# Banded attention: the matmuls that spread a head pair's inverse sums, moved from behind the last transposes to the end of the turn

### Which function is being tuned?

```python
def banded_attention(q, k, v, half_window, slopes, dist_scale, sink=None):
    ...
    s = jnp.einsum('nbqhgd,nbkhd->nbhgqk', qb, kw,
                   preferred_element_type=jnp.float32) * (dh ** -0.5) + bias
    s = jnp.where(mask[None, :, None, None], s, NEG)
    m = s.max(axis=-1)
    ...
    p = jnp.exp(s - m[..., None])
    l = p.sum(axis=-1)
    if sink is not None:
        l = l + jnp.exp(sk - m)
    o = jnp.einsum('nbhgqk,nbkhd->nbqhgd', p, vw.astype(jnp.float32))
    o = o / jnp.moveaxis(l, -1, 2)[..., None]
```

### What does the change do?

The 16 matmuls, with the two waits ahead of them, leave `pt` for a function of their own, called at the end of the turn, after the dense steps that are left and after `pv`. The instructions of all other engines, and what they wait for, stay as they are.

```diff
                         ins = pe.transpose(PS[:, 3 + hh, c * P:c * P + P], win_p(p, hh)[:, 1 + c * P:1 + c * P + P], ident)
                     ins.then_inc(wa.pt, 1)
+            def sums_spread(p):
+
                 if p % QT == QT - 1:
                     pe.wait_ge(wa.r, p // QT + 1)
                     pe.wait_ge(wa.pc[0], win_copied(p) - 1)
@@ -1801,6 +1803,8 @@
                     next(x)
                 if p >= 3:
                     pv(p - 3)
+                if 2 <= p < WIN_PAIRS + 2:
+                    sums_spread(p - 2)
```

### Where does the old version spend its time?

One profiled execution on the slowest core, in us unless ns is written; L12 is line 12 of the kernel. 1 busy time (PEld: TensorE's weight loads), 2 busy tenths in 40 slices (PEclk: granted clock), 3 DMA queues, 4 the chain that ended last, 5 costly groups with the idle time before them and its releaser, 6 DMA issues.

```text
span 2758.8 us, 35513 instructions
## 1 busy us (share of the span) xinstructions
PE 2633.1 (95%) x14709; PEld 2105.2 (76%) x14709; DVE 1130.6 (41%) x1967; ACT 691.1 (25%) x1354; POOL 1307.9 (47%) x544
## 2 busy tenths in 40 slices
PE   6998999999999989999999899899999999999998
PEld 5877667888888765678888766688888787788887
DVE  3244264666641432646666524412222234322224
ACT  4244343111122444531111233310001333300101
POOL 3543024665565420255555462356656431465562
PEclk8999899999999998999999999999999999999999
DMA  6321023555433210135554210222232220122321
GB/s 204 101 59 47 16 62 109 163 188 187 147 95 89 58 44 16 62 122 168 183 183 138 80 62 32 76 101 92 91 106 91 77 62 31 62 92 97 101 91 61
DMA packets 221949, 265.36 MB, mean 96 GB/s; under 512 B 19200, under 2 KB 196952, under 8 KB 221688
## 3 DMA queue, kind: packets, MB, share of 16 engines
q1 hardware_dynamic: 219432, 256.84, 29.0%
q10 hardware_dynamic: 2384, 6.62, 0.7%
HBM read 258.72 MB, written 4.72 MB: 95 GB/s over the span
## 4 chain that ended last, share of the span: by engine, by line
PE 66%; DVE 2%; ACT 2%; issue 0%; POOL 0%; PEldq 0%; PEld 0%; DVEq 0%; ACTq 0%
PE PS L946 8%; PE PS L950 7%; PE PS L949 7%; PE PS L914 4%; PE PS L919 4%; PE PS L918 4%; PE PS L1632 2%; PE PS L1636 2%; PE PS L1635 2%; PE PS L1910 1%; PE PS L1963 1%; PE PS L930 1%; PE PS L1786 1%; PE PS L1755 1%; PE PS L933 1%; PE PS L934 1%
## 5 line engine op out<-in xcount | busy, mean ns | idle before, releaser
L826 POOL TENSOR_SCALAR WH<-RAW 128x2048 fp32r<-128x2048 f32 x178 | 340.9, 1915 | 1202.0 <-issue 1011.4
L828 POOL TENSOR_TENSOR WL<-RAW,WH 128x2048 fp32r<-128x2048 f32 x178 | 821.4, 4615 | 14.9
L946 PE MATMUL PS<-Hh,WL 128*128 128x512 f32 x1152 | 448.6, 389 | 0.0
L949 PE MATMUL PS<-Hl,WH 128*128 128x512 f32 x1152 | 448.2, 389 | 0.0
L950 PE MATMUL PS<-Hh,WH 128*128 128x512 f32 x1152 | 448.2, 389 | 0.0
L2539 DVE SCALAR_TENSOR_TENSOR X<-PS,X 128x512 f32<-128x512 f32 x304 | 208.9, 689 | 229.4 <-PE PS L1636 137.1
L950 PEld LDWEIGHTS PS<-Hh,WH 128*128 128x128 f32 x1152 | 216.3, 188 | 45.0
L946 PEld LDWEIGHTS PS<-Hh,WL 128*128 128x128 f32 x1152 | 216.3, 188 | 45.0 <-issue 0.4
L949 PEld LDWEIGHTS PS<-Hl,WH 128*128 128x128 f32 x1152 | 216.3, 188 | 44.8
L2895 DVE TENSOR_TENSOR PS<-SQ,PS 128x512 f32<-128x512 f32 x44 | 30.6, 696 | 436.8 <-PE PS L950 436.8
L1632 PE MATMUL PS<-U,WL 128*128 128x512 f32 x512 | 202.8, 396 | 3.6 <-DVE X L2539 3.6
(11 more groups left out here) (505 smaller groups left out, 4808.1 us busy)
## 6 DMA issues: line engine op xcount, KB each, us to landing
RAW<-in_w_ff SPq DMA_DIRECT2D x64, 1024.0 KB, 5.2
PROJ<-in_ada_w SPq DMA_DIRECT2D x48, 1024.0 KB, 8.3
RAW<-in_ffn_w_in SPq DMA_DIRECT2D x44, 1024.0 KB, 5.1
RAW<-in_ffn_w_out SPq DMA_DIRECT2D x22, 1024.0 KB, 4.9
RAW<-in_w_in SPq DMA_DIRECT2D x20, 1024.0 KB, 5.4
RAW<-in_w_out SPq DMA_DIRECT2D x8, 1024.0 KB, 5.0
RAW<-in_a_w_in SPq DMA_DIRECT2D x6, 1024.0 KB, 4.9
RAW<-in_b_w_in SPq DMA_DIRECT2D x12, 512.0 KB, 4.7
```

The source lines that it names most:

```text
L826: pool.tensor_scalar(WH[b][:, :], RAW[b][:, :], 1.0, 1.0, ALU.mult, ALU.mult).then_inc(s.split_hi, 1)
L828: pool.tensor_tensor(WL[b][:, :], RAW[b][:, :], WH[b][:, :].bitcast(F32), ALU.subtract).then_inc(s.split_done, 1)
L946: ins = mm(bank, WL[b][:, col:col + P], Hh[:, k, :], start=k == 0, stop=False)
L949: mm(bank, WH[b][:, col:col + P], Hl[:, k, :], start=False, stop=False)
```

### How long did it take before?

| | |
|---|---|
| median of 3 runs | 2761.33 us (2750.06 to 2763.71) |
| the profiled execution, time / span | 2760.54 us / 2758.8 us |
| TensorE matmul busy | 2633.1 us, 95% |
| ScalarE busy | 691.1 us, 25% |
| VectorE busy | 1130.6 us, 41% |
| GpSimd busy | 1307.9 us, 47% |

### Did it help?

Run time stayed within half a per cent, down by 0.33%.

| | before | after |
|---|---|---|
| median of 22 runs | 2756.55 us (2750.06 to 2763.71) | 2750.07 us (2737.14 to 2754.1) |
| ratio of after to before, 95% interval | | 0.9967 [0.9959, 0.9976] |
| span of the profiled execution | 2758.8 us | 2746.4 us |
| the banded stage, first scores to the first matmul behind the last turn | 147.28 us | 136.55 us |

The account below looks back on a forecast made before the run. The prediction took TensorE to bound the kernel where the change acts; removing eight waits on ScalarE's copy, 8.3 us, gave 2761.3 - 8.3 = 2753.0 us, with 2745 to 2761 us as the range.

Parts of the forecast that it names:

- TensorE bounds the stage: Banded stage: TensorE busy 95.83 of 103 us, ScalarE 42.77, VectorE 47.55; TensorE's idle time mostly waits for ScalarE's copy.
- the cover would be long enough: Between transposes and spread: over 2 us of TensorE's work, against a copy that ended 1.0 us after the transposes.
- the wait would not come back: Next tile's transposes into bank 3: the spread's 0.60 us copy should end about a microsecond before the bank is needed.
- The dearest way to the other side: ScalarE late with exponentials or bank: 1.2 us eight times, less 8.3 us, about 2763 us; slower by over 0.5%: chance 0.03.
- The wait should be gone in all eight places: Before the spread's 16 matmuls: TensorE's eight waits for ScalarE's copy of bank 3, 8.3 us together, all vanish.
- The sum, 8.3 us: Whole kernel: the eight removed waits alone, 2761.3 - 8.3 = 2753.0 us, a gain of 0.3%.
- the gain of one place: At one spread in the banded stage: TensorE's wait for ScalarE's copy of bank 3, 1.14 us in the example.

### Why was the prediction right, and what its sum missed?

The main cause is the wait that the change took away. Two words first: a turn is TensorE's work from one tile's scores to the next tile's, and the form of a stationary tile is its rows by its columns. After the transposes of a head pair's last tile, TensorE stood still for 1.14 us, in seven places, until ScalarE had copied the transposes out of PSUM bank 3, which the 16 small matmuls of the spread also write; ScalarE had the exponentials of the tile in front to finish first. With the matmuls moved, TensorE waits there for nothing. Each of the seven turns takes 5.24 us instead of 6.81 us, and the stage with the banded attention 136.55 us instead of 147.28 us. The cause shows without any move on TensorE: with ScalarE's copy alone put ahead of the exponentials, the wait fell by 0.79 us and the turn by 0.80 us.

- The prediction said that TensorE bounds the stage and stands idle there mostly for ScalarE's copy. That was right. The wait was read from the row that names the releaser, and its length is what came back when it was shortened.
- That the cover would be long enough was right in seven places, with room to spare. The prediction counted one or two dense steps (three matmuls each) and the product with the values, over 2 us; all seven places have two dense steps, and the spread begins 1.02 us after the copy's end. The dense steps suffice: with the spread behind them and ahead of the values the turn takes the same 5.24 us.
- That the wait would not come back was right for the seven places. The spread's own copy ends 0.94 us before the next transposes into the bank; the forecast was about a microsecond. The dearest way to the other side, ScalarE late with the exponentials eight times over, did not occur: the one wait on an exponential stayed one wait of 1.2 us.
- "The wait should be gone in all eight places", worth 8.3 us together, fails at the eighth, which the prediction took to be like the others. The last spread waited only 0.35 us before and has no dense step to move behind. Moved behind a part of the values, it comes later, and the first matmul behind the last turn waits 0.46 us for the copy of the spread. From the last scores to the stage's end the time went from 8.91 to 9.02 us.
- The sum, 8.3 us, was too small for the stage, which gave 10.73 us. The mis-sized term is the gain of one place: it was taken as the wait alone, 1.14 us, and measured 6.81 - 5.24 = 1.57 us, in the mean of the seven 1.56 us. Behind the transposes the spread stood between matmuls with stationary tiles of 128 by 128, so TensorE changed the form of the tile to 128 by 64 for it and back, which the prediction did not count. Now it stands beside the values, which have its form, and two changes are saved. With the copy early and the spread between two dense steps, without a wait but with those two changes, the turn took 5.60 us: 0.36 us for the two. The remaining 0.06 us appear where a wait stands ahead of the spread: with ScalarE's copy alone put early the turn took 6.01 us, of which 0.35 us were wait, and 5.66 us are 0.06 us over the 5.60 us. What they are was not taken apart.
- With this remainder counted in, 7 x (1.14 + 0.36 + 0.06) = 10.9 us, less 0.1 us at the last spread and 0.1 us of small differences in the other turns, is the stage's 10.7 us.
- The forecast of 2753.0 us counted from 2761.3 us, the median of three runs; over 22 runs the kernel before has 2756.55 us and the kernel after 2750.07 us. The 9.1 us that the ratio gives, 6.6 to 11.3 us, hold both the 8.3 us forecast and the 10.7 us of the stage, so the correction of the size rests on the traces. That forecast and median lie 2.9 us apart is in part luck: the start was 4.8 us too high, the stage's gain 2.4 us too low, and the medians moved by 6.5 us only. The range, 2745 to 2761 us, also held the kernel before, so that the time fell into it says little; what bears the mechanism out is the stage and its turns.

The Trainium skill, "TensorEngine Tiling (Array Packing)", section "Key Properties", says that changing the tiling mode, and not just the tile, drains TensorE. The traces agree in kind: the weight loads, which otherwise run ahead, stand idle where the form changes without a wait on an engine, in a turn with a spread of the kernel after for 0.36 us from 128 by 128 to 128 by 64, 0.17 us from there to 64 by 128 (the scores) and 0.55 us from there to 128 by 128. That a drain is what fills these gaps is the page's statement; the runs show only where they stand and what two of them cost together.

### What carries over to other kernels?

When a matmul must reuse a PSUM bank that another engine is still copying out, put work that is due anyway between the two, and check three things in the trace: that the cover is longer than the copy's delay, that the bank is free again before its next writer, and that the last round has any cover at all. Place the moved matmuls beside others whose stationary tile has the same form: here that was worth 0.36 us a time on top of a wait of 1.14 us. If TensorE's order can't be changed, the engine that copies can take the copy ahead of work that nothing waits for yet: with the copy ahead of the exponentials the stage gained 5.67 us, half of the 10.73 us here.

### What did the runs show of the hardware?

Changing from stationary tiles of 128 by 128 to 128 by 64 and back cost 0.36 us of TensorE's time at a granted clock of 1.00, 0.18 us a change in the mean: the turn took 5.60 us with the spread between two dense steps and 5.24 us with it beside the values, with the same matmuls and no wait on another engine. Between the values (128 by 64) and the spread (128 by 64) there is no gap of the weight load at all. The busy time holds a part of such costs, since the ends of the matmuls are modelled: the same matmuls of the stage count 136.52 us busy before and 133.60 us after. So here the distance from one start to the next was the safer measure.
